# Two weight tiles behind each LayerNorm multiplied with the un-normalised residual and corrected when they leave PSUM

## The diff under test

With `d` the shifted residual, `W` a weight tile, `g` and `b` gain and bias, the tile's output is `rstd * W(g d) - rstd * mean(d) * (W g) + W b`. For the first two tiles behind each of the four LayerNorms TensorE now multiplies `W` with `g d` (high part by ScalarE, low part by VectorE, made while the residual is still being built). `W g` and `W b`, called gain sums here, are eight two-column matmuls for each tile: those of the first stand inside the last product tile of the old group, those of the second inside the first early tile, where the moment sums now stand too. VectorE forms `mean * rstd`, and for each of the two tiles a row of corrections, the product with `rstd` and the sum of the two, between the pieces of the normalisation. The normalised parts feed the third and fourth tile. The shift reads its mean from PSUM without a copy by ScalarE. Ahead of a mixer the two low-rank gate products, formerly inside the third tile, stand ahead of the tiles that use the normalised parts, and the mixer's small weights are loaded a group earlier.

```diff
@@ -490,6 +498,12 @@
 
     g0, tiles = group_tiles(name)
     width = WIDTH[g0]
+    if name in RAMPS:
+        done = 2 * EARLY
+        for m in range(done):
+            if m >= EARLY:
+                sp.wait_ge(b.w_summed, EARLY * RAMPS.index(name) + m - EARLY + 1)
+            load_tile(sp, b, Index(g0 + m), weights, m, width)
...
-        done = 3
-        pool.wait_ge(b.shifted, 8 * RAMPS.index(name) + 8)
-        for m in range(2):
-            split_lo(pool, b, Index(g0 + m), width)
-        ramp_lo(pool, b, name)
+        done = 2 * EARLY + 1
+        for m in range(done):
+            early_split_lo(pool, b, name, m)
...
 RAMPS = ("mix_in0", "up2a", "mix_in1", "up3a")
+EARLY = 2
 HALF = W8 // 2
 TRAIL = 2
 
 
+def early_split_lo(pool, b, name, m):
+
+    if m == 1:
+        pool.wait_ge(b.shifted, 8 * RAMPS.index(name) + 8)
+    if m == 2 * EARLY:
+        ramp_lo(pool, b, name)
+    else:
+        split_lo(pool, b, Index(FIRST[name] + m), W8)
+
...
+        if half:
+            mm.then_inc(b.half_free, 1)
+        if k == pieces - 1:
+            mm.then_inc(b.gemm_done, 1)
+        if after is not None:
+            after(k)
...
+        self.lows = {4: (0,), 5: (1, 2), 6: (3,)} if self.narrow else {4: (0, 1, 2, 3), 5: (4,), 6: (5, 6)}
+        self.lows |= {7: range(4 if self.narrow else 7, KD)}
...
+def norm_sums_pe(pe, b, x, step):
+
+    if x.narrow:
+        if step == 0:
+            pe.wait_ge(b.shift_summed, x.added("q3"))
+            moment_pe(pe, b, x, 1, b.ntmp[:, 0])
+            pe.wait_ge(b.shift_summed, x.added("q5"))
+            moment_pe(pe, b, x, 0, b.rstd[:, :])
+        if step == 1:
+            moment_pe(pe, b, x, 1, b.ntmp[:, 1])
+            pe.wait_ge(b.shifted, 8 * x.n + 7)
+            moment_pe(pe, b, x, 0, b.h[:, 6, :])
+        if step == 2:
+            pe.wait_ge(b.shift_squared, 8 * x.n + 7)
+            moment_pe(pe, b, x, 1, b.mixed[:, 1])
+    elif step == 1:
+        if x.plain:
+            pe.wait_ge(b.plain_summed, 6)
+            pe.matmul(b.O[:, 1, :], b.k["ones"], b.mixed[:, 1], start=True, stop=False)
+        pe.wait_ge(b.shift_summed, x.added("q6"))
+        moment_pe(pe, b, x, 0, b.acc[:, :], True)
+        moment_pe(pe, b, x, 1, b.mixed[:, 0], True)
+    if step != 3:
         return
...
     if x.plain:
         pe.wait_ge(b.plain_squared, KD)
         pe.matmul(b.O[:, 1, :], b.k["ones"], b.rstd[:, :], start=False, stop=True)
     pe.wait_ge(b.shifted, 8 * x.n + 8)
-    pe.matmul(b.O[:, 0, :], b.k["ones"], b.h[:, 7, :], start=False, stop=True).then_inc(b.first_moment, 1)
+    moment_pe(pe, b, x, 0, b.h[:, 7, :], stop=True).then_inc(b.first_moment, 1)
     pe.wait_ge(b.shift_squared, 8 * x.n + 8)
-    pe.matmul(b.S[:, 1, :], b.k["ones"], square_at(b, x, 7), start=False, stop=True).then_inc(b.second_moment, 1)
+    moment_pe(pe, b, x, 1, square_at(b, x, 7), stop=True).then_inc(b.second_moment, 1)
+
+
+def gain_sums_pe(pe, b, x, j, part):
+
+    g = Index(FIRST[x.ramp] + j)
+    for k in part:
+        if k == 0:
+            pe.wait_ge(b.loaded[g.slot], g.turn(1, 16))
+            if j == 0:
+                free_bank(pe, b, x.w_at)
+                wait(pe, b.w_taken, x.n)
+        mm = pe.matmul(b.X[:, x.w_at.slot, 2 * j:2 * j + 2], b.raw[:, g.slot, k * P:(k + 1) * P], x.gain_and_bias(b, k),
+                       start=(k == 0), stop=(k == KD - 1))
+        if k == KD - 1:
+            mm.then_inc(b.w_summed, 1)
+
+
+def last_product_after(pe, b, x, pieces):
+
+    per = -(-KD // pieces)
+    return lambda k: gain_sums_pe(pe, b, x, 0, range(min(KD, k * per), min(KD, (k + 1) * per)))
+
+
+def early_pe(pe, b, x):
+
+    g0, (hi, lo) = FIRST[x.ramp], x.early(b)
+
+    def after(k):
+        gain_sums_pe(pe, b, x, 1, range(k, k + 1))
+        norm_sums_pe(pe, b, x, k)
+
+    gemm(pe, b, Index(g0), hi, lo, KD, lambda k: pe.wait_ge(b.early_lo, KD * x.n + k + 1), after=after)
+    gemm(pe, b, Index(g0 + 1), hi, lo, KD)
 
 
 def norm_products_pe(pe, b, x, hi, lo, pieces, ready):
     for m in range(KD):
-        gemm(pe, b, Index(x.g0 + m), hi, lo, pieces, ready if m == 0 else None)
-        norm_tile_pe(pe, b, x, m)
+        last = x.split and m == KD - 1
+        gemm(pe, b, Index(x.g0 + m), hi, lo, pieces, ready if m == 0 else None,
+             after=last_product_after(pe, b, x, pieces) if last else None)
+        norm_part_pe(pe, b, x, m)
+    if x.split:
+        early_pe(pe, b, x)
+    else:
+        for step in range(4):
+            norm_sums_pe(pe, b, x, step)
 
 
...
             act.wait_ge(b.shift_summed, x.added(free[k]))
         act.activation(square_at(b, x, k), b.h[:, k, :], ACT.Square).then_inc(b.shift_squared, 1)
+        if x.split:
+            act.activation(x.early(b)[0][:, k, :], b.h[:, k, :], ACT.Copy, scale=v_(b, x.gain, k)).then_inc(b.early_hi, 1)
+
+
+EARLY_SPLITS = (0, 2)
 
 
...
@@ -807,12 +897,17 @@
             act.wait_ge(b.nlo_ready, x.nhi + k + 1)
         act.activation(b.h[:, k, :], b.h[:, k, :], ACT.Identity, bias=v_(b, x.bias, k)).then_inc(b.h_ready, 1)
 
+    if x.split:
+        act.wait_ge(b.w_summed, EARLY * (n + 1))
+        act.activation(b.wcol[:, :], b.X[:, x.w_at.slot, 0:2 * EARLY], ACT.Copy).then_inc(b.w_taken, 1)
     for k in range(KD):
         act.wait_ge(b.normed, 8 * n + k + 1)
         if x.split:
             act.activation(b.n_hi[:, k, :], b.h[:, k, :], ACT.Identity, bias=v_(b, x.bias, k)).then_inc(b.nhi_ready, 1)
             if k >= 2:
                 biased(k - 2)
+            if k in EARLY_SPLITS:
+                split_hi(act, b, Index(FIRST[x.ramp] + EARLY + EARLY_SPLITS.index(k)))
...
         dve.wait_ge(b.evacuated, x.g0 + k + 1)
-        dve.tensor_tensor(h[k], h[k], b.mean[:, :], ALU.subtract).then_inc(b.shifted, 1)
+        dve.scalar_tensor_tensor(h[k], b.S[:, 0, :], -1.0 / (2 * P), h[k], ALU.mult, ALU.add).then_inc(b.shifted, 1)
     acc, total = b.acc[:, :], b.mixed[:, 0]
...
+        for k in x.lows.get(m, ()):
+            dve.wait_ge(b.early_hi, KD * n + k + 1)
+            dve.scalar_tensor_tensor(x.early(b)[1][:, k, :], h[k], v_(b, x.gain, k), x.early(b)[0][:, k, :], ALU.mult,
+                                     ALU.subtract).then_inc(b.early_lo, 1)
 
...
@@ -907,13 +1007,35 @@
     for k in range(*AHEAD):
         centre(k)
     dve.wait_ge(b.scale_ready, 2 * n + 2)
+    if x.split:
+        dve.scalar_tensor_tensor(b.mean[:, :], b.O[:, 0, :], -1.0 / D, b.rstd[:, :], ALU.mult, ALU.mult).then_inc(b.early_tmp, 1)
+
+    def early_products(j):
+        g = Index(FIRST[x.ramp] + j)
+        if j == 0:
+            dve.wait_ge(b.w_taken, n + 1)
+            dve.wait_ge(b.early_tmp, 5 * n + 1)
+        dve.tensor_scalar(b.sq[:, j], b.mean[:, :], b.wcol[:, 2 * j:2 * j + 1], b.wcol[:, 2 * j + 1:2 * j + 2], ALU.mult,
+                          ALU.add).then_inc(b.early_tmp, 1)
+        dve.wait_ge(b.gemm_done, g.n + 1)
+        dve.tensor_tensor(x.first_tile(b, j), b.G[:, g.slot, :], b.rstd[:, :], ALU.mult).then_inc(b.early_tmp, 1)
+
+    def early_take(j):
+        y = x.first_tile(b, j)
+        dve.wait_ge(b.early_tmp, 5 * n + 2 * j + 3)
+        dve.tensor_tensor(y, y, b.sq[:, j], ALU.add).then_inc(b.evacuated, 1)
+
     for k in range(KD):
         dve.wait_ge(b.centred, 8 * n + k + 1)
         dve.scalar_tensor_tensor(h[k], h[k], v_(b, x.gain, k), b.rstd[:, :], ALU.mult, ALU.mult).then_inc(b.normed, 1)
         if k + AHEAD[1] < KD:
             centre(k + AHEAD[1])
+        if x.split and k in (2, 4):
+            early_take(k // 2 - 1)
         if x.split and k:
             low(k - 1)
+        if x.split and k in (1, 3):
+            early_products(k // 2)
     if x.split:
...
     if not scaled:
         act.wait_ge(b.evacuated, g0)
-    chunk(Index(g0), Index(g0 + 1), c0, 0, W8, W8, name in RAMPS)
-    with act.Fori(0, HC - 2) as i:
-        chunk(Index(g0 + 2, i), Index(g0 + 3, i), c0 + 1 + i, bass.ds(i + 1, 1), W8, W8)
+    chunk(Index(g0), Index(g0 + 1), c0, 0, W8, W8, early=name in RAMPS)
+    done = 1
+    if name in RAMPS:
+        chunk(Index(g0 + 2), Index(g0 + 3), c0 + 1, 1, W8, W8, ramp=True)
+        done = 2
...
 
-    ramp_gemms_n(pe, b, f"mix_in{l}", 48 + 24 * l)
-
     def gate_up():
         pe.wait_ge(b.mix_w_in, 48 * (l + 1))
         pe.wait_ge(b.evacuated, g0 + M_GA + 1)
+        pe.wait_ge(b.w_taken, 2 * l + 1)
         for d in range(2):
             p, rows = x_at(l, "AUP", d), slice(32 * d, 32 * d + RANK)
             free_bank(pe, b, p)
             pe.matmul(b.X[:, p.slot, :], b.aup[rows, :], b.mx[rows, M_GA, :], start=True, stop=True).then_inc(b.posted, 1)
 
-    ramp_next_n(pe, b, f"mix_in{l}", gate_up)
-    for m in range(3, SCAN_TILE):
+    gate_up()
+    ramp_gemms_n(pe, b, f"mix_in{l}", 48 + 24 * l)
+    ramp_next_n(pe, b, f"mix_in{l}")
+    for m in range(2 * EARLY + 1, SCAN_TILE):
         tile(m)
...
-
-
-def mix_out_pe(pe, b, l, half, m, part):
```

(105 more changed lines are left out.)

## The program it belongs to

```python
def layer_norm(x, g, b):
    mu = jnp.mean(xf, axis=-1, keepdims=True)
    var = jnp.mean(jnp.square(xf - mu), axis=-1, keepdims=True)
    return (xf - mu) * lax.rsqrt(var + EPS) * g + b
...
    h = layer_norm(x, ln_in_g, ln_in_b)
    for l in range(DEPTH):
        mix = token_mixers(h, cos, sin, w_in[l], ...)        # starts with h @ w_in
        h = layer_norm(DN_ALPHA * h + mix, ln1_g[l], ln1_b[l])
        h = layer_norm(DN_ALPHA * h + conv_ffn(h, w_up[l], w_dw[l], w_down[l]), ln2_g[l], ln2_b[l])   # starts with h @ w_up
```

## Where the time went without the edit

| | before |
|---|---|
| time, median of 3 runs | 2616.91 us (2615.49 to 2617.88) |
| span of the profiled execution | 2611.2 us |
| TensorE products | 2491.7 us, 95% of the span |
| VectorE | 1739.3 us, 67% |
| ScalarE | 1032.6 us, 40% |
| GpSimd | 967.6 us, 37% |
| chain that ended last | PE 78%, DVE 10%, ACT 6%, POOL 3% |
| mean granted clock of TensorE | 0.987 |

### One profiled run, no edit

How to read it: one execution, slowest core, us unless ns; L and a number is a source line. 1 busy time by engine, 2 the same in 40 slices (tenths; PEclk the granted TensorE clock), 3 DMA queues, 4 the chain that set the end, 5 groups by cost and what they waited for, 6 DMA issues and landing times.

```text
span 2611.2 us, 33921 instructions
## 1 busy us (share of the span) xinstructions
PE 2491.7 (95%) x11278; PEld 1911.8 (73%) x11278; DVE 1739.3 (67%) x2281; ACT 1032.6 (40%) x1630; POOL 967.6 (37%) x393
## 2 busy tenths in 40 slices
PE   8999899999999999999899889999989988999997
PEld 6776788888767688888676457788767645778876
DVE  7654873677677776376796667728669655881875
ACT  4443432232344532233653643313345364431333
POOL 2222444444310144444262124445436303444542
PEclk9999999999999999999999999999999999999999
DMA  4211223232322222222221022222322102222222
GB/s 171 76 59 47 90 97 104 88 103 91 107 80 73 78 98 102 88 96 102 68 88 42 21 69 88 101 85 96 107 73 82 54 11 81 73 98 93 91 101 77
DMA packets 65631, 218.53 MB, mean 84 GB/s; under 512 B 8448, under 2 KB 8704, under 8 KB 65408
## 3 DMA queue, kind: packets, MB, share of 16 engines
q1 hardware_dynamic: 64672, 215.84, 24.4%
q10 hardware_dynamic: 864, 1.44, 0.2%
HBM read 208.86 MB, written 2.10 MB: 81 GB/s over the span
## 4 chain that ended last, share of the span: by engine, by line
PE 78%; DVE 10%; ACT 6%; POOL 3%; issue 2%; DMA 0%; DVEq 0%; ACTq 0%; SPq 0%; POOLq 0%
PE bank_G L610 23%; PE bank_G L612 22%; PE bank_G L611 22%; POOL wlo L504 3%; DVE conv_up L1040 2%; ACT whi L581 1%; PE bank_X L2249 1%; DVE prod L1060 1%; DVE h L887 1%; PE bank_S L1636 1%; PE bank_S L2153 1%; PE bank_X L1664 1%; PE bank_O L1889 1%; PE bank_O L1650 1%; DVE conv_up L1039 1%
## 5 line engine op out<-in xcount | busy, mean ns | idle before, releaser
L504 POOL TENSOR_TENSOR wlo<-raw,whi 128x1024 fp32r<-128x1024 f32 (+2 forms) x363 | 914.6, 2520 | 1532.1 <-ACT whi L581 1517.2
L610 PE MATMUL bank_G<-n_hi,whi 128*128 128x512 f32 x2264 | 910.0, 402 | 58.1 <-DVE n_lo L891 27.2
L611 PE MATMUL bank_G<-n_lo,whi 128*128 128x512 f32 x2264 | 887.0, 392 | 0.0
L612 PE MATMUL bank_G<-n_hi,wlo 128*128 128x512 f32 x2264 | 886.9, 392 | 0.0
L581 ACT ACTIVATE whi<-raw 128x1024 fp32r<-128x1024 f32 (+2 forms) x391 | 406.3, 1039 | 671.4 <-PE bank_G L612 670.1
L610 PEld LDWEIGHTS bank_G<-n_hi,whi 128*128 128x128 f32 x2264 | 428.2, 189 | 179.8 <-DVE n_lo L891 36.3
L612 PEld LDWEIGHTS bank_G<-n_hi,wlo 128*128 128x128 f32 x2264 | 428.1, 189 | 91.9
L611 PEld LDWEIGHTS bank_G<-n_lo,whi 128*128 128x128 f32 x2264 | 428.9, 189 | 88.1 <-issue 4.3
L610 PE MATMUL bank_G<-a_hi,whi 128*128 128x512 f32 x704 | 276.6, 393 | 5.4 <-DVE a_lo L1062 3.5
L611 PE MATMUL bank_G<-a_lo,whi 128*128 128x512 f32 x704 | 274.1, 389 | 0.0
L612 PE MATMUL bank_G<-a_hi,wlo 128*128 128x512 f32 x704 | 274.0, 389 | 0.0
(11 more groups left out here) (334 smaller groups left out, 2701.2 us busy)
## 6 DMA issues: line engine op xcount, KB each, us to landing
raw<-in_w_mix_in SPq DMA_DIRECT2D x42, 512.0 KB, 3.2
raw<-in_w_hyb_in SPq DMA_DIRECT2D x25, 512.0 KB, 3.3
raw<-in_w_diff_in SPq DMA_DIRECT2D x24, 512.0 KB, 3.2
raw<-in_w_up0a SPq DMA_DIRECT2D x22, 512.0 KB, 3.2
raw<-in_w_up0b SPq DMA_DIRECT2D x22, 512.0 KB, 3.2
raw<-in_w_up1a SPq DMA_DIRECT2D x22, 512.0 KB, 3.2
raw<-in_w_up1b SPq DMA_DIRECT2D x22, 512.0 KB, 3.2
raw<-in_w_up2a SPq DMA_DIRECT2D x22, 512.0 KB, 3.2
```

What stands on the lines that cost most here:

```text
L504: pool.tensor_tensor(b.wlo[:, g.slot, 0:width], b.raw[:, g.slot, 0:width], b.whi[:, g.slot, 0:width], ALU.subtract).then_inc(b.lo_ready, 1)
L610: pe.matmul(out, b.whi[:, g.slot, w], hi[:, hi_at + k, :], start=(k == 0), stop=False)
L611: pe.matmul(out, b.whi[:, g.slot, w], lo[:, lo_at + k, :], start=False, stop=False)
L612: mm = pe.matmul(out, b.wlo[:, g.slot, w], hi[:, hi_at + k, :], start=False, stop=(k == pieces - 1))
```

## A guess before measuring

At each LayerNorm boundary the bound was taken to pass from TensorE to VectorE. Two mixer boundaries saving 4 us each, two FFN boundaries losing 0.5 each and a little from TensorE's clock gave about 9 us off: 2608 us, between 2592 and 2624.

## On the chip

New time over old: 1.0121, so slower.

| | before | after |
|---|---|---|
| time, median | 2616.2 us (2613.8 to 2617.9) | 2648.2 us (2644.6 to 2649.1) |
| ratio after / before | | 1.0121, 95% interval 1.0107 to 1.0135 |
| span of the profiled execution | 2611.2 us | 2642.7 us |
| mean granted clock of TensorE | 0.987 | 0.985 |

A forecast was written before the change was run, and what follows sets the result against it.

The forecast's parts named there:

- TensorE waits at the boundary for VectorE, and the early tiles fill the wait.: At the four LayerNorms: TensorE waits 27.2 us in all for the first normalised low part; two tiles go there.
- The moments come later, by 2.8 us of gain sums and 2.7 us of interleaved pieces.: At each boundary: sixteen gain sums ahead of the moments, and four pieces interleaved with the moment sums, delay the moments.
- the 10.9 us: At each boundary: TensorE's time for two early tiles, the most a boundary can give back; 43 us over four.
- VectorE's seven operations cost at most 5.7 us.: At each boundary: VectorE gains seven operations, sized from two that took 1.62 us together in the same stretch.
- The normalised parts end some 10 us later.: VectorE at each LayerNorm: later moments and added operations delay the normalised parts some 10 us; VectorE paces the next two tiles.
- Ahead of a mixer VectorE's idle time behind the norm takes the delay up, and 3 to 5 us are saved.: At the two boundaries ahead of a mixer: VectorE has idle time afterwards, so 3 to 5 us are saved at each.
- Ahead of an FFN the first chunk starts 5 us later, and 0 to 1 us is lost.: At the FFN boundaries: VectorE paces with only 4.2 us idle; the start comes about 5 us later, partly regained.
- The other way that the prediction named: VectorE's delay goes through the first FFN half, 5 us each, mixers give nothing: 2627 us; slower overall was given 0.19.
- TensorE's clock no longer falls in the gap.: At the LayerNorm boundaries: with the gap filled, TensorE's clock does not fall there, which saves a little.

## Afterwards

### Why the prediction was wrong

The forecast was 2608 us, 9 us faster; measured were 2648 us, 32 us slower. The main cause: the normalisation on VectorE ends 12.8 to 14.9 us later at each LayerNorm than before, and what stands behind it sets the pace, not TensorE's products. VectorE's first convolution starts 9.7 and 11.0 us later at the FFNs, ScalarE reads the gate product 9.4 and 8.1 us later at the mixers, and 5.5, 7.6, 8.8 and 8.4 us are lost there; the two early tiles save TensorE time that it then spends waiting. With VectorE's part shortened the time comes back: five VectorE operations left out at each boundary, 2.7 us, gave 8 us, by the traces 2.1 to 2.9 us at each; the moment sums put ahead of the early tiles let the normalisation end 2.3 us sooner at each FFN and gave 2.3 us at each; GpSimd's splits of the third and fourth tile cut to an eighth let it end 3.4 and 3.5 us sooner at the FFNs and gave 2.9 and 3.4 us. (That last run came to 2628.1 us, 20 us back, but at the mixers it also cut the splits of 16 later tiles.)

- *TensorE waits at the boundary for VectorE, and the early tiles fill the wait.* Right: the wait for the low parts went from 27.2 to 4.3 us, and TensorE ran from the last old product at 1267.89 to the last early one at 1285.83 without a gap.
- *The moments come later, by 2.8 us of gain sums and 2.7 us of interleaved pieces.* About right: 5.5 us forecast, 7.3 us at the first and 5.9 us at the second LayerNorm. A gain sum lengthened the spacing of products by 0.23 us, 1.9 us for the eight ahead of the early tiles. The sixteen at a boundary also cost TensorE 3.7 us of the 10.9 us; the forecast had them only as a delay of the moments.
- *VectorE's seven operations cost at most 5.7 us.* They cost 3.9 us: 0.6 us for the product of mean and rstd, 3.3 us for the rest.
- *The normalised parts end some 10 us later.* This step failed by a term that was not there at all. The low parts ended 12.8 to 14.9 us later. The weights of the third and fourth tile are split on GpSimd inside the normalisation now, where GpSimd had been idle for 19.8 us before (first LayerNorm), and VectorE's low parts of two pieces were held until the split was over: 2.95 and 2.27 us instead of 0.74 us, 3.7 us at a boundary. In the old group the same happened to the early tiles' own low parts, four of them in 5.70 us, and the last old tile then waited 1.73 us for VectorE.
- *Ahead of a mixer VectorE's idle time behind the norm takes the delay up, and 3 to 5 us are saved.* This step failed too, and in its direction: 8.8 and 8.4 us were lost. VectorE's idle time there had been a wait for the mixer's gates, and these stand in ScalarE's order behind the normalisation. At the first mixer TensorE delivered the gate product by 1290.84 us, but ScalarE read it at 1305.47, against 1295.87 before. The direction fails at the forecast size too: with seven of eight gain sums left out the low parts at the second mixer were 10.2 us late, about as forecast, and 4.9 us were still lost. That the loss at the mixers goes by way of ScalarE's gates is read from the traces, where the gates' lateness and the loss agree within 0.8 us in four kernels; no run brought the gates alone forward to show it. The 7.58 us wait for the sixth tile's low part was only where that lateness became visible: with the fourth tile moved ahead of the gates the waits there were 2.2 us at most and the kernel took 2656.9 us.
- *Ahead of an FFN the first chunk starts 5 us later, and 0 to 1 us is lost.* Right that VectorE sets the pace, but mis-sized: the first chunk started 9.7 us later at the second LayerNorm (19.2 us less 9.5 us lost earlier), and 11.0 us later at the fourth, and 5.5 and 7.6 us were lost. With GpSimd's splits narrowed the low parts were 10.1 us late, as forecast, and 2.6 and 4.2 us were still lost. A part was regained, as expected, in the chunks that follow: the next ones at the second LayerNorm came after 7.5 and 9.4 us where the kernel before took 9.8 and 10.9 us. The other way that the prediction named, 5 us lost at each FFN and nothing gained at the mixers, 2627 us, had the FFNs nearly right and the mixers not.
- *TensorE's clock no longer falls in the gap.* It fell later instead. In the kernel before it was 0.58 over the 10 us behind the gap. The granted clock is the third-last figure of each row of these windows of the change around the first LayerNorm:

```profile
1268.00:1286.00 18.00, 18.00 (x78) 12.98 (x76) 14.41 (x20) 9.24 (x13) 4.63 (x2) 1.00 0.14 48
1286.00:1291.00 5.00, 1.51 (x6) 0.57 (x6) 5.00 (x9) 2.32 (x4) 0.34 (x2) 1.00 0.31 107
1291.00:1296.00 5.00, 3.70 (x9) 2.11 (x8) 5.00 (x7) 1.82 (x3) 2.18 (x1) 0.66 0.28 93
1311.00:1319.00 8.00, 0.50 (x1) 0.50 (x2) 7.60 (x9) 6.32 (x9) 3.18 (x2) 0.75 0.00 0
1319.00:1330.00 11.00, 11.00 (x44) 8.87 (x43) 10.41 (x19) 4.43 (x5) 4.36 (x2) 0.87 0.28 97
```

It stays at 1.00, 2.4 GHz, through the early tiles, and drops behind the idle stretches that follow; the mean over the span went from 0.987 to 0.985.

What stays open: moment sums ahead of the early tiles, one gain sum of eight and narrowed splits together came to 2618.5 us, no better than the kernel before, so 7 us of the 37 us that they gave alone overlap. How much of the 20 us of the narrowed splits came from VectorE at the mixers, and why taking the fourth tile ahead of the gates on ScalarE cost as much as it did, is not settled.

### What to carry to other kernels

Filling a wait of one engine pays only if the chain that ends the wait is not made longer by as much; here two tiles of 10.9 us were bought with 13 to 15 us on that chain. Work moved into an idle stretch also brings its helpers there: ask which engine prepares its operands, and whether that one then stands in the way of the engine on the critical chain. Remove a long wait only after looking at what stands behind it in the same order, since another wait may show the same lateness.

### What the hardware showed

A VectorE operation with two inputs in SBUF did not run beside a GpSimd split: it started with it or during it and ended about 0.54 us behind it, 2.95 us and 2.27 us for a 0.74 us operation, and fell to 1.02 and 0.73 us with the split narrowed to 128 columns. A `tensor_scalar` from SBUF to SBUF was held as well, 2.96 us instead of 0.69 us, in the run with the fourth tile moved. An operation whose first input is in PSUM ran for its usual 0.68 us inside the split that began at 1290.80. The Trainium skill, page "SBUF — State Buffer", section "Who interferes with whom", says that a VectorE instruction with two SBUF inputs contends with a GpSimd instruction that reads SBUF, that a `tensor_scalar` can contend too, in its two-port modes, that the shared port pair is an exclusive lock, and that the order of issue decides which of the two is blocked; the trace agrees, with 2.95 us where a GpSimd split of 2.40 us began at the same time. GpSimd's own splits kept their 2.4 us there.

Two-column matmuls between products were not small: 0.23 us each by the spacing, in two passes, as much as a 512-column product in the same stretch (0.68 us for three).
